# Forgetting attention with V padded by ones: the sums come out of the product, each head is scaled once, 64 units written out

## The diff under test

The padding of V holds ones in place of zeros. A product with V therefore gives, in the 64 partitions that belong to the padding, the sum of the probabilities of each query, 64 times over. The probabilities stay unscaled; after the four units of a head VectorE takes the reciprocal of those sums (64 partitions of 512) and multiplies the head's values by it. Each head has a bank of PSUM of its own, and two banks take turns. The maximum is negated by the reduction itself, and the exponential no longer gives row sums. V is transposed from where it lies, without a copy. All 64 units are written out, and the pipeline is no longer emptied in between.

```diff
-        P.e.memset(K.vT[:, :, :, :], 0.0).then_inc(P.sem("vT_cleared"), P.adds("vT_cleared"))
+        P.e.memset(K.vT[:, :, :, :], 1.0).then_inc(P.sem("ones_filled"), P.adds("ones_filled"))
...
-        P.e.activation(K.vs[:, :], flat(K.v1[:, sl(t), :]), ACT.Copy).then_inc(P.sem("v_staged"), P.adds("v_staged"))
...
+    def halves(self, u):
+
+        return slice(64 * u, 64 * u + 64), slice(64 - 64 * u, 128 - 64 * u)
 
     def dve(self, K, P):
...
+        def normalised(h):
+            values, sums = self.halves(h % 2)
+            bank = self.OUT[h % 2]
             P.e.wait_ge(P.sem("att_out_done"), P.due("att_out_done"))
+            P.e.reciprocal(K.att_r[values, :], K.PS[sums, bank, 0:S]).then_inc(P.sem("dve_order"), P.adds("dve_order"))
+            P.e.wait_ge(P.sem("dve_order"), P.due("dve_order", 0))
+            P.e.tensor_tensor(K.att_f[values, :], K.PS[values, bank, 0:S], K.att_r[values, :], ALU.mult).then_inc(P.sem("head_taken"), P.adds("head_taken"))
...
+            P.e.tensor_tensor(K.XL[:, pair, 0:S], K.att_f[:, :], K.XH[:, pair, 0:S].bitcast(F32), ALU.subtract).then_inc(P.sem("dve_order"), P.adds("dve_order"))
+
+        for n in range(self.N + 2):
+            if n < self.N:
+                pair, u, b = self.UNITS[n]
+                s, nk = n % 3, 128 * (b + 1)
+                P.e.wait_ge(P.sem("logits_done"), P.due("logits_done"))
+                P.e.reduce_max(K.st[:, s, 1:2], K.PS[:, s, 0:nk], AX.X, negate=True).then_inc(P.sem("max_negated"), P.adds("max_negated"))
+            if n >= 2:
+                s, nk = n % 2, 128 * (self.UNITS[n - 2][2] + 1)
+                P.e.wait_ge(P.sem("probs_transposed"), P.due("probs_transposed"))
+                P.e.tensor_copy(K.pT[:, s, 0:nk], K.PS[:, (3, 6)[s], 0:nk]).then_inc(P.sem("probsT_ready"), P.adds("probsT_ready"))
+            if n % 8 == 4 and n + 8 < self.N:
+                self.stage_dve(K, P, pair + 1)
+            if n % 4 == 3 and n >= 7:
+                normalised((n - 7) // 4)
+            if n % 8 == 5 and n >= 8:
+                low_part(n // 8 - 1)
+        normalised(15)
+        low_part(7)
...
-                P.e.activation(K.pr[:, s, 0:nk], K.PS[:, s, 0:nk], ACT.Exp, bias=K.st[:, s, 1:2],
-                               accum_out=K.st[:, s, 2:3]).then_inc(P.sem("exp_done"), P.adds("exp_done"))
...
+            P.e.activation(K.pr[:, s, 0:nk], K.PS[:, s, 0:nk], ACT.Exp, bias=K.st[:, s, 1:2]).then_inc(P.sem("exp_done"), P.adds("exp_done"))
+            if n % 8 == 4 and pair < 7:
+                self.stage_act(K, P, pair + 1)
+            if n % 8 == 6 and pair < 7:
+                take_v(pair + 1)
+            if n % 8 == 3 and pair:
+                high_part(pair - 1)
...
+                for kb in range(b + 1):
+                    last = P.e.matmul(K.PS[:, self.OUT[u], 128 * b:128 * b + 128], K.vT[:, 2 * (pair % 2) + u, kb, :],
+                                      K.pT[:, m % 2, 128 * kb:128 * kb + 128], start=(m % 4 == 0 and kb == 0), stop=(m % 4 == 3 and kb == b))
+                if m % 4 == 3:
+                    last.then_inc(P.sem("att_out_done"), P.adds("att_out_done"))
```

More of the change, by code:

```diff
@@ L983, with stage_dve, stage_act @@
 class ForgettingAttention(Stage):
-    UNITS = [(pair, u, b) for pair in range(2) for u in range(2) for b in range(S // 128)]
+    UNITS = [(pair, u, b) for pair in range(KT) for u in range(2) for b in range(S // 128)]
     N = len(UNITS)
-    def stage_dve(self, K, P, t, pair):
+    OUT = (4, 7)
+    def stage_dve(self, K, P, pair):
         for u in range(2):
-            h = sl(2 * t + u)
-            last = P.e.tensor_scalar(K.ka[96:112, 2 * pair + u, :], K.c_rows[0:16, :], K.ident[0:16, h], -1.0, ALU.mult, ALU.mult)
+            h = sl(2 * pair + u)
+            last = P.e.tensor_scalar(K.ka[96:112, 2 * (pair % 2) + u, :], K.c_rows[0:16, :], K.ident[0:16, h], -1.0, ALU.mult, ALU.mult)
         last.then_inc(P.sem("c_staged"), P.adds("c_staged"))
-    def stage_act(self, K, P, t, pair):
+    def stage_act(self, K, P, pair):
         for u in range(2):
[L1005 to L1008, removed]
+            half, j = slice(64 * u, 64 * u + 64), 2 * (pair % 2) + u
+            P.e.activation(K.qa[0:64, j, :], K.q1[half, pair, :], ACT.Copy, scale=0.125)
+            P.e.activation(K.ka[0:64, j, :], K.k1[half, pair, :], ACT.Copy)
+            last = P.e.activation(K.qa[64:80, j, :], K.c_rows[0:16, :], ACT.Copy, scale=K.ident[0:16, sl(2 * pair + u)])
         last.then_inc(P.sem("qk_staged"), P.adds("qk_staged"))
-        P.e.activation(K.vs[:, :], flat(K.v1[:, sl(t), :]), ACT.Copy).then_inc(P.sem("v_staged"), P.adds("v_staged"))
     def ahead_dve(self, K, P):
         P.e.wait_ge(P.sem("rows_filled"), P.due("rows_filled", 0))
-        self.stage_dve(K, P, 0, 0)
+        self.stage_dve(K, P, 0)
     def ahead_act(self, K, P):
@@ L1018, in ahead_act, with low_part @@
         P.e.wait_ge(P.sem("tile_evacuated0"), P.due("tile_evacuated0", 0, less=-2))
-        self.stage_act(K, P, 0, 0)
+        self.stage_act(K, P, 0)
+    def halves(self, u):
+        return slice(64 * u, 64 * u + 64), slice(64 - 64 * u, 128 - 64 * u)
     def dve(self, K, P):
-        stage = lambda t, pair: self.stage_dve(K, P, t, pair)
-        def low_part(t, pair):
+        def normalised(h):
+            values, sums = self.halves(h % 2)
+            bank = self.OUT[h % 2]
             P.e.wait_ge(P.sem("att_out_done"), P.due("att_out_done"))
+            P.e.reciprocal(K.att_r[values, :], K.PS[sums, bank, 0:S]).then_inc(P.sem("dve_order"), P.adds("dve_order"))
+            P.e.wait_ge(P.sem("dve_order"), P.due("dve_order", 0))
+            P.e.tensor_tensor(K.att_f[values, :], K.PS[values, bank, 0:S], K.att_r[values, :], ALU.mult).then_inc(P.sem("head_taken"), P.adds("head_taken"))
+        def low_part(pair):
@@ L1026, in low_part @@
             P.e.wait_ge(P.sem("att_out_hi"), P.due("att_out_hi"))
[L1027 to L1053, removed]
@@ L1056, in dve @@
[L1056 to L1061, removed]
-    def act(self, K, P):
[L1064 to L1072, removed]
-                if n % 8 == 0:
[L1074 to L1080, removed]
-                P.e.activation(K.pr[:, s, 0:nk], K.PS[:, s, 0:nk], ACT.Exp, bias=K.st[:, s, 1:2],
-                               accum_out=K.st[:, s, 2:3]).then_inc(P.sem("exp_done"), P.adds("exp_done"))
[L1083 to L1111, removed]
-                    P.e.wait_ge(P.sem("probs_ready"), P.due("probs_ready"))
-                    for kb in range(self.UNITS[m][2] + 1):
-                        c = slice(128 * kb, 128 * kb + 128)
-                        last = P.e.transpose(K.PS[:, (3, 6)[m % 2], c], K.pr[:, m % 3, c], K.ident[:, :])
-                    last.then_inc(P.sem("probs_transposed"), P.adds("probs_transposed"))
[L1117 to L1123, removed]
-                    P.e.wait_ge(P.sem("probsT_ready"), P.due("probsT_ready"))
-                    for kb in range(b + 1):
-                        last = P.e.matmul(K.PS[:, (4, 7)[pair], 128 * b:128 * b + 128], K.vT[:, 2 * pair + u, kb, :],
-                                          K.pT[:, m % 2, 128 * kb:128 * kb + 128], start=(m % 8 == 0 and kb == 0), stop=(m % 8 == 7 and kb == b))
-                    if m % 8 == 7:
-                        last.then_inc(P.sem("att_out_done"), P.adds("att_out_done"))
-        P.loop(4, body, v_staged=2, v_transposed=2, qk_staged=2, c_staged=2, logits_done=16,
-               probs_ready=16, probs_transposed=16, probsT_ready=16, vT_ready=2, att_out_done=2, att_out_lo=2)
-        P.count("att_out_lo", 2)
-        P.count("exp_done", 4 * self.N)
@@ new lines, in dve, with take_v, high_part @@
+        normalised(15)
+        low_part(7)
+        P.count("exp_done", self.N)
+    def act(self, K, P):
+        def take_v(pair):
+            P.e.wait_ge(P.sem("v_transposed"), P.due("v_transposed"))
+            for u in range(2):
+                c = self.halves(u)[0]
+                last = P.e.activation(K.vT[:, 2 * (pair % 2) + u, :, c], K.PS[:, 5, :].rearrange("p (k c) -> p k c", c=128)[:, :, c], ACT.Copy)
+            last.then_inc(P.sem("vT_ready"), P.adds("vT_ready"))
+        def high_part(pair):
+            P.e.wait_ge(P.sem("head_taken"), P.due("head_taken", 2))
+            P.e.activation(K.XH[:, pair, 0:S], K.att_f[:, :], ACT.Copy).then_inc(P.sem("att_out_hi"), P.adds("att_out_hi"))
+        P.e.wait_ge(P.sem("ones_filled"), P.due("ones_filled"))
+        take_v(0)
+        for n, (pair, u, b) in enumerate(self.UNITS):
+            s, nk = n % 3, 128 * (b + 1)
+            P.e.wait_ge(P.sem("logits_done"), P.due("logits_done"))
+            P.e.wait_ge(P.sem("max_negated"), P.due("max_negated"))
+            P.e.activation(K.pr[:, s, 0:nk], K.PS[:, s, 0:nk], ACT.Exp, bias=K.st[:, s, 1:2]).then_inc(P.sem("exp_done"), P.adds("exp_done"))
[5 more added lines that the diff above has]
+                high_part(pair - 1)
+        high_part(7)
+        P.count("att_out_done", 16)
```

(38 more changed lines are left out.)

## What the kernel has to compute

```python
c = jnp.cumsum(logf, axis=1).transpose(0, 2, 1)
scale = 1.0 / np.sqrt(hd)

def block(args):
    qi, cqi, st = args
    logits = jnp.einsum('bhqd,bhkd->bhqk', qi, k).astype(jnp.float32) * scale
    logits = logits + (cqi[..., :, None] - c[:, :, None, :])
    t_pos = st + jnp.arange(QB, dtype=jnp.int32)
    logits = jnp.where(s_pos[None, :] <= t_pos[:, None], logits, -jnp.inf)
    p = jax.nn.softmax(logits, axis=-1)
    return jnp.einsum('bhqk,bhkd->bhqd', p.astype(v.dtype), v)
```

## The kernel as it stood

| | us |
|---|---|
| time, median of three | 3714.08 |
| span of the profiled execution | 3716.8 |
| TensorE busy, whole span | 3499.9 (94%) |
| VectorE busy, whole span | 1987.9 (53%) |
| ScalarE busy, whole span | 1240.8 (33%) |
| attention, first row maximum starts | 166.6 |
| attention, last row maximum starts | 298.2 |

### One profiled run, no edit

How to read it: one execution, slowest core, us unless ns; L and a number is a source line. 1 busy time by engine, 2 the same in 40 slices (tenths; PEclk the granted TensorE clock), 3 DMA queues, 4 the chain that set the end, 5 groups by cost and what they waited for, 6 DMA issues and landing times.

```text
span 3716.8 us, 56702 instructions
## 1 busy us (share of the span) xinstructions
PE 3499.9 (94%) x23327; PEld 2877.9 (77%) x23327; DVE 1987.9 (53%) x2858; ACT 1240.8 (33%) x1631; POOL 0.2 (0%) x4
## 2 busy tenths in 40 slices
PE   7989999999899999889999989999998887999998
PEld 6767888787788878668887768887887884878886
DVE  3575746435575654575344455344576665745434
ACT  3354424323443332353223343223522113333222
POOL 0000000000000000000000000000000000000000
PEclk9999999999899999999999999999999998999999
DMA  4102222221122222112223212222233002022221
GB/s 140 68 0 68 91 99 93 91 92 67 46 86 95 97 96 93 57 57 91 102 91 102 79 57 91 97 96 91 94 119 117 4 4 94 1 79 91 101 91 68
DMA packets 50283, 297.10 MB, mean 80 GB/s; under 512 B 6703, under 2 KB 7855, under 8 KB 17076
## 3 DMA queue, kind: packets, MB, share of 16 engines
q1 hardware_dynamic: 36720, 267.40, 21.1%
q10 hardware_dynamic: 13380, 27.00, 2.0%
HBM read 284.05 MB, written 10.33 MB: 79 GB/s over the span
## 4 chain that ended last, share of the span: by engine, by line
PE 86%; DVE 9%; ACT 3%; issue 2%; ACTq 0%; DVEq 0%; PEldq 0%
PE PS L284 13%; PE PS L285 13%; PE PS L286 13%; PE PS L394 7%; PE PS L395 7%; PE PS L396 7%; PE PS L1814 2%; PE PS L1815 2%; PE PS L1816 2%; PE PS L2315 1%; DVE X L705 1%; PE PS L2308 1%; PE PS L2708 1%; PE PS L2318 1%; PE PS L207 1%
## 5 line engine op out<-in xcount | busy, mean ns | idle before, releaser
L169 DVE TENSOR_TENSOR WL<-W,WH 128x2048 fp32r<-128x2048 f32 x255 | 584.5, 2292 | 759.8 <-ACT WH L159 754.2
L159 ACT ACTIVATE WH<-W 128x2048 fp32r<-128x2048 f32 x255 | 487.7, 1912 | 1124.5 <-PE PS L396 575.1
L284 PE MATMUL PS<-XH,WH 128*128 128x512 f32 x2160 | 845.9, 392 | 4.3 <-issue 2.7
L285 PE MATMUL PS<-XL,WH 128*128 128x512 f32 x2160 | 842.2, 390 | 0.0
L286 PE MATMUL PS<-XH,WL 128*128 128x512 f32 x2160 | 842.1, 390 | 0.0
L284 PEld LDWEIGHTS PS<-XH,WH 128*128 128x128 f32 x2160 | 406.4, 188 | 95.0 <-issue 10.9
L285 PEld LDWEIGHTS PS<-XL,WH 128*128 128x128 f32 x2160 | 406.4, 188 | 85.2 <-issue 1.5
L286 PEld LDWEIGHTS PS<-XH,WL 128*128 128x128 f32 x2160 | 406.2, 188 | 84.3
L612 DVE TENSOR_TENSOR PS<-PS,R 128x512 f32<-128x512 f32 x248 | 171.0, 697 | 434.3 <-PE PS L286 431.7
L394 PE MATMUL PS<-HH,WH 128*128 128x512 f32 (+1 forms) x960 | 375.0, 391 | 1.2
L396 PE MATMUL PS<-HH,WL 128*128 128x512 f32 (+1 forms) x960 | 373.9, 390 | 0.0
(11 more groups left out here) (463 smaller groups left out, 4631.5 us busy)
## 6 DMA issues: line engine op xcount, KB each, us to landing
W<-in_weights SPq DMA_DIRECT2D x255, 1024.0 KB, 4.8
gate_spill<-slots ACTq DMA_DIRECT2D x16, 256.0 KB, 2.0
gates<-gate_spill ACTq DMA_DIRECT2D x2, 2048.0 KB
X<-in_x ACTq DMA_DIRECT2D x8, 256.0 KB, 8.9
x_spill<-X ACTq DMA_DIRECT2D x1, 2048.0 KB, 8.6
X<-x_spill ACTq DMA_DIRECT2D x1, 2048.0 KB
out<-X ACTq DMA_DIRECT2D x8, 256.0 KB, 2.1
bias<-bias_spread ACTq DMA_DIRECT2D x4, 256.0 KB
```

Of the source, the lines that this page charges most:

```text
L159: P.e.activation(K.WH[:, s, :], K.W[:, s, :], ACT.Copy).then_inc(P.sem("hi_ready"), P.adds("hi_ready"))
L169: P.e.tensor_tensor(K.WL[:, s, :], K.W[:, s, :], K.WH[:, s, :].bitcast(F32), ALU.subtract).then_inc(P.sem("weights_split"), P.adds("weight ...
L284: P.e.matmul(out, wh[:, k, c], xh[:, k, r], start=(k == 0), stop=False)
L285: P.e.matmul(out, wh[:, k, c], xl[:, k, r], start=False, stop=False)
```

## Forecast, written ahead of the run

VectorE's order of work was taken to bound forgetting attention: 106.8 - 44.5 + 66 + 11 = 139 us, plus 16 us for blocks and 6 us at the ends, 161 us; 3714 + 22 = 3736 us, range 3716 to 3752.

## On the chip

The edit cost 1.0% of the run time.

The changed kernel takes 3755.18 us (median of 4, 3745.01 to 3758.27) beside 3715.26 us for the kernel before on the same chip: 1.0103 times, 95% interval 1.0088 to 1.0119, so slower. The profiled execution has a span of 3756.4 us, 39.6 us above the 3716.8 us of before.

What follows compares the result with a forecast made beforehand.

Steps and rivals of the forecast that it cites:

- 22 us more: Forgetting attention: the stage was to take 161 us, 22 us more than before, giving 3736 us for the kernel.
- The rate of the reciprocal: VectorE, once per head: 7.8 ns an element, so 4.1 us for 512 elements and 66 us for sixteen.
- The block: VectorE, each head: 4.1 us without maximum or transpose evacuation, 4.8 us with the multiplication; 1 us per head added, 16 us.
- The failed step: Forgetting attention: VectorE's 139 us plus 16 us and 6 us gives 161 us, with no term for a lower clock.
- strongest rival: VectorE: a 512-element reciprocal streams at 0.7 us, VectorE falls to about 85 us, kernel 3698 us; chance of faster 0.15.

## Afterwards

### Why the prediction was right in direction and too small in size

**The main cause.** The change puts a reciprocal of 64x512 elements on VectorE once per head, and it takes 3.355 us each time, 53.7 us in all, where the 64 reciprocals of one element that it replaces took 9.9 us. With only that operation replaced by a multiplication of the same tiles, 0.688 us, the kernel took 3698.73 us, 0.9958 of before; with it, 3755.18 us, 1.0103 of before. It costs in three ways: as work of VectorE, as a block in which TensorE runs out of transposed probabilities, and through the clock of TensorE, 0.91 in the stage where it was 1.00 before. That it would be dear, that VectorE would be the engine that sets the pace, and that the kernel would get slower was forecast with 0.80 and came so. The size was not: 22 us more were forecast and 40 us measured, and 3755.18 us is 3 us above the upper end of the range.

**The rate of the reciprocal.** Forecast were 4.1 us from two short ones (2 and 8 elements, 157 and 204 ns). Measured are 3.355 us for 512 and 0.951 us for 128 elements: (3355 - 951) / 384 = 6.26 ns an element, with 0.15 us fixed. The direction was right, the sum 66 us too high by 12.3 us; a slope over six elements is a weak base. The Trainium skill, "VectorE: DVE Perf Modes", section "First, the fixed hardware budget", has the reciprocal divide iteratively with a repeat count of 8. That fits a cost far above a streaming operation. Read as eight cycles an element at the page's 0.96 GHz, which is an estimate, it would be 4.3 us for 512 elements; the measured 3.355 us decides.

**The block.** The prediction put a head at 8.7 us of VectorE work and added 1 us because VectorE makes no maximum and no copy during a reciprocal. Measured, a head at full clock takes 9.99 us (19.98 for two), with 8.2 us of VectorE work (16.39 for two) and 1.8 us of standing. The work was put 0.5 us too high, the standing 0.8 us too low, and so they nearly cancel, which is luck: with the clock kept full by useless matmuls the stage, from its first transpose at 165.3 us to 328.8 us, took 163.5 us where 161 us were forecast. That the block costs beside the sum was shown: cut into four parts with a unit's other work between them (and the high and low part of a pair four units later), the reciprocals took 6.9 us more in all, and yet two heads took 18.20 us in place of 19.98 us, 3726.06 us for the kernel.

**The failed step.** The forecast that the stage takes 161 us, 22 us more than before, takes the full clock of before for granted and puts its loss at nothing. It did not stay. Before, the longest wait of TensorE in the stage was 1.4 us and the granted clock 1.00. After, TensorE waits 43.0 us in sixteen waits, fifteen of them 2.66 to 3.42 us long, and 5.61 us at the end; the granted clock of the stage is 0.91, that is, it is at 1.2 instead of 2.4 GHz for parts of it. With useless matmuls filling those holes (V's next transposes moved behind them) the clock was 1.00, and the stage ended 10.0 us earlier although no useful work was taken away: 24.0 us later than before in place of 34.0 us, close to the 22 us of the forecast. The kernel then took 3740.78 us, 1.0078 of before, which would have been inside the range. The Trainium skill, "TensorE: Matmul & The Clock Gate", Part 1, says that a gate sets the clock by how busy the array has been; the trace agrees, with 0.91 and 1.00 for the same useful work.

**The sum as measured.** The next stage starts 34.0 us later. Eight pairs at full clock give 8 x (19.98 - 17.39) = 20.7 us. From the first reciprocal to the fifteenth, seven pairs, it takes 147.8 us (177.47 to 325.26), not 7 x 19.98 = 139.9: 7.9 us for the clock. TensorE stands 5.61 us in front of the next stage, not 1.53: 4.1 us. The remaining 1.3 us are near what the last head lost, by the clock again: its reciprocal starts 7.99 us behind the one before it, and 6.47 us with the holes filled. Behind the stage seven fewer matmuls start in 20 us, 7 x 0.23 = 1.6 us. So at a marker of a later stage, a group of VectorE that first starts at 1421.6 us before and at 1457.0 us after, the delay is 35.4 us. The 4 us between that and the 39.6 us of the whole span come later, in work that the change doesn't touch: small reciprocals of a later block first start at 3156.0 us before and at 3195.1 us after, 39.1 us later. The kernel with only the loop written out is ahead by 2.7 us at the first marker, 7.2 us at the second and 8.9 us at its end, so differences of this size arise there without this change; what makes them stays open.

**What the change would have given.** The prediction's strongest rival was 3698 us, if the reciprocal streams like its neighbours. It does not, but the price was right for an operation that does: with one in its place 3698.73 us were measured. TensorE was then busy 78.30 of 80 us, so that is near what this order of work can give. The written-out loop alone, in the kernel before, is not shown to give anything (0.9994, interval 0.9984 to 1.0003).

### What to carry to other kernels

Before small operations are gathered into one large one, price that one in its own shape: 64 reciprocals of one element took 9.9 us, sixteen of 512 took 53.7 us, since its time goes with the elements in the free direction. A long instruction on an engine that feeds a pipeline costs its duration and the standing of those that it feeds; cutting it between their deliveries gives part back. And where TensorE gets holes that it didn't have, add the clock to the sum, in the stage and behind it.

### What the runs showed of the hardware

- VectorE's reciprocal takes 6.26 ns an element from 128 to 512 elements, against (677 - 280) / 384 = 1.03 ns for a copy from PSUM; 64 partitions in place of 128 didn't shorten an operation on two tensors of 512 elements (689 ns for the multiplication, against 692 ns for the subtraction of before).
- Useless matmuls made this stage faster: 33.83 us more of busy TensorE (153.50 against 119.67 us) came with an end 10.0 us earlier.
- The 20 us behind the stage lost matmuls (81 in place of 88, clock 0.91) behind a stand of 5.61 us, and just as many behind one of 2.9 us where the reciprocal was replaced by a multiplication; behind one of 1.53 us, in the kernel before, they lost none.
- The clock fell in some pairs and not in others, though the holes were alike: pairs of heads took from 19.98 to 22.66 us in one execution. Of the four runs of the changed kernel the fastest, 3745.01 us, had a mean clock of 0.977, the others, 3753.57 to 3758.27 us, 0.973 or 0.974. So the granted clock is a likely source of spread from run to run; the kernel before had 1.00 in this stage in the execution that was profiled.
